# The end of a two-layer f32 block: final RMS norm in token rows instead of feature rows

**Profiler page.** One profiled execution on the slowest core, in us unless ns is written; L12 is line 12 of the kernel. 1 busy time (PEld: TensorE's weight loads), 2 busy tenths in 40 slices (PEclk: granted clock), 3 DMA queues, 4 the chain that ended last, 5 costly groups with the idle time before them and its releaser, 6 DMA issues. The chain is left out here.

```text
span 2512.1 us, 35064 instructions
## 1 busy us (share of the span) xinstructions
PE 2274.5 (91%) x14379; PEld 1175.3 (47%) x14380; DVE 736.5 (29%) x1539; ACT 299.2 (12%) x625; POOL 102.2 (4%) x122
## 2 busy tenths in 40 slices
PE   6999889799999999898789888889999788889996
PEld 4444468744444444446478753244433233234433
DVE  2423555513556564443555220000011010010011
ACT  2110341201000000111321110000000000000002
POOL 0000012102000000000021000000000000000000
PEclk8999989999999999999888989999999999999998
DMA  9324500023434343233000179999889999999884
GB/s 346 78 67 148 170 2 4 3 67 104 151 117 168 117 165 104 76 84 101 1 2 3 46 289 409 414 410 404 287 331 411 410 413 411 414 410 407 300 341 182
DMA packets 211856, 525.48 MB, mean 209 GB/s; under 512 B 35681, under 2 KB 89144, under 8 KB 211337
## 3 DMA queue, kind: packets, MB, share of 16 engines
q1 hardware_dynamic: 210841, 521.14, 55.9%
q0 software_dynamic: 880, 2.36, 0.3%
HBM read 522.39 MB, written 1.05 MB: 208 GB/s over the span
## 5 line engine op out<-in xcount | busy, mean ns | idle before, releaser
L1261 PE MATMUL bank<-hT,ring 128*128 128x512 f32 x704 | 306.6, 596 | 3.9 <-ACT hT L1519 3.9
L1404 PE MATMUL bank<-ring,work 128*64 128x512 f32 (+2 forms) x1104 | 259.4, 536 | 23.4 <-DMA ring<-in_moe_w_gate 9.0
L1309 PE MATMUL bank<-hT,ring 128*128 128x512 f32 (+1 forms) x704 | 263.6, 535 | 0.0
L2436 DVE TENSOR_TENSOR work<-work,bank 128x512 f32<-128x512 f32 (+1 forms) x42 | 26.5, 642 | 737.5 <-PE bank L1404 737.5
L1261 PEld LDWEIGHTS bank<-hT,ring 128*128 128x128 f32 x704 | 134.7, 192 | 174.4 <-issue 173.0
L1309 PEld LDWEIGHTS bank<-hT,ring 128*128 128x128 f32 x704 | 133.3, 190 | 127.4 <-issue 122.6
L1404 PEld LDWEIGHTS bank<-ring,work 128*64 128x64 f32 (+1 forms) x1104 | 103.3, 148 | 172.2 <-issue 148.0
L1430 PE MATMUL bank<-ring,work 128*64 128x512 f32 (+1 forms) x576 | 159.7, 597 | 19.0 <-DMA ring<-in_moe_w_down 19.0
L1404 PE MATMUL bank<-work 128*64 128x512 f32 (+1 forms) x576 | 160.5, 598 | 13.2 <-DMA work<-in_moe_w_up 9.3
L1271 PE MATMUL bank<-work,ring 128*128 128x512 f32 x352 | 152.7, 592 | 0.0
L1404 PE MATMUL bank<-qz,work 128*64 128x512 f32 (+2 forms) x560 | 140.4, 554 | 9.9 <-DMA qz<-in_moe_w_gate 7.2
(11 more groups left out here) (298 smaller groups left out, 2190.6 us busy)
## 6 DMA issues: line engine op xcount, KB each, us to landing
ring<-in_moe_w_down SPq DMA_DIRECT2D x144, 512.0 KB, 14.4
ring<-in_moe_w_gate SPq DMA_DIRECT2D x126, 512.0 KB, 14.1
ring<-in_moe_w_up SPq DMA_DIRECT2D x108, 512.0 KB, 13.9
work<-in_moe_w_up SPq DMA_DIRECT2D x108, 512.0 KB, 14.4
ring<-in_w_mod SPq DMA_DIRECT2D x96, 512.0 KB, 4.9
qz<-in_moe_w_gate SPq DMA_DIRECT2D x90, 512.0 KB, 14.1
work<-in_moe_w_down SPq DMA_DIRECT2D x72, 512.0 KB, 13.3
ring<-in_w_in SPq DMA_DIRECT2D x38, 512.0 KB, 5.6
```

Of the source, the lines that this page charges most:

```text
L1261: last = T.matmul(ps[2 * ft + which][:, lo:N_TOK], wide(sg + which)[:, k, ft * P:(ft + 1) * P], hT[:, k, lo:N_TOK], start=(k == 0), stop=( ...
L1309: last = T.matmul(ps[n % 4][:, t0:N_TOK], wide(s)[:, k, half * P:(half + 1) * P], hT[:, k, t0:N_TOK], start=(k == 0), stop=(k == KT - 1))
L1404: last = T.matmul(ps[bank + (0 if narrow else c)][r_, 0:w], xg[:, kt, r_], tiles[:, k, c * w:(c + 1) * w], start=(kt == 0), stop=(kt == KT ...
L2436: last = V.tensor_tensor(matok[:, c * 512:c * 512 + w], msil[:, c * 512:c * 512 + w], ps[2 + c][:, 0:w], ALU.mult)
```

**Old kernel.**

| what | us |
|---|---|
| time before, median of 3 | 2508.58 (2507.86 to 2510.08) |
| profiled execution, its own time | 2513.98 |
| span in its trace | 2512.1 |
| TensorE busy | 2274.5 (91%) |
| TensorE weight load busy | 1175.3 (47%) |
| VectorE busy | 736.5 (29%) |
| ScalarE busy | 299.2 (12%) |
| GpSimd busy | 102.2 (4%) |
| out<-hT, 1024 KB, issue to landing | 4.1 |

**Reference program.**

```python
def rms_norm(x, g):
    xf = x.astype(jnp.float32)
    y = xf * lax.rsqrt(jnp.mean(xf * xf, axis=-1, keepdims=True) + RMS_EPS)
    return (y * g.astype(jnp.float32)).astype(x.dtype)

def reference(x, c, ctx, c_ctx, ..., final_norm_g):
    for layer in range(DEPTH):            # 2 layers
        ...
        x = x + mod_x[2] * mix_x
        ...
        if layer % 2 == 0:
            x = x + mod_x[5] * swiglu(hx2, ffn_w_gate[i], ffn_w_up[i], ffn_w_down[i])
        else:
            x = x + mod_x[5] * moe_swiglu(hx2, moe_router[i], moe_w_gate[i], moe_w_up[i], moe_w_down[i])
        ...
    return rms_norm(x, final_norm_g)      # (1, 256, 1024) f32
```

**Modification.** At the end x is turned first, from xT, into four banks with the tokens on the partitions (bank 2t + half holds 512 of the 1024 features of token tile t). ScalarE squares each bank with a row sum for every token, VectorE adds the two sums of a token, ScalarE takes Ln and Exp, and VectorE multiplies each bank in one instruction by the token's root and by the weight, which GpSimd's queue has loaded as a row, broadcast to all partitions, at the start of the expert stage. Each token tile is stored by a DMA of its own once its two products are done. The two phase barriers of the old end are gone, and the load of the table with Ln and Exp stands ahead of the last barrier.

```diff
--- before.py
+++ after.py
@@ -289,6 +289,9 @@
         topi = sb("topi", [P, 2, 8], U32)
         rms_r, at = carve(0, N_TOK)
         rms_s, at = carve(at, N_TOK)
+        fin_sq, fin_sum = rms_s[:, 0:2 * TT], rms_s[:, 2 * TT:4 * TT]
+        out_rows = hT[:, 0:4, :].rearrange("p (t k) n -> p t (k n)", t=2)
+        g_rows = hT[:, 4:6, :].rearrange("p k n -> p (k n)")
 
         ident = con[:, K_ID:K_ID + P]
         ones = con[:, K_ONE:K_ONE + P]
@@ -388,6 +391,8 @@
         aT_ready, y_copied = sem("aT_ready"), sem("y_copied")
         scattered, scatter_added = sem("scattered"), sem("scatter_added")
         meta_ready = sem("meta_ready")
+        final_in, out_turned = sem("final_in"), sem("out_turned")
+        out_squared, out_summed, out_root = sem("out_squared"), sem("out_summed"), sem("out_root")
         rows_out, out_done = sem("rows_out"), sem("out_done")
 
 
@@ -611,10 +616,10 @@
                 with sp.If(p < n_over):
                     e = sp.value_load(meta[0:1, bass.ds(p + 1, 1)], min_val=0, max_val=N_EXPERTS - 1)
                     moe_pass(p + N_EXPERTS, e)
-            sp.wait_ge(rows_out, 2)
-            sp.dma_start(out[0].rearrange("(t p) n -> p t n", p=P),
-                         hT[:, 0:4, :].rearrange("p (t k) n -> p t (k n)", t=2)).then_inc(out_done, 16)
-            sp.wait_ge(out_done, 16)
+            for t in range(2):
+                sp.wait_ge(rows_out, 2 * (t + 1))
+                sp.dma_start(out[0][t * P:(t + 1) * P, :], out_rows[:, t, :]).then_inc(out_done, 16)
+            sp.wait_ge(out_done, 2 * 16)
 
 
 
@@ -1475,12 +1480,12 @@
                         with pe.If(p < n_over):
                             either(p + N_EXPERTS)
                     link.end_phase()
-            rms(SEQ, 2 * N_LAYERS)
-            link.end_phase()
-            for k in range(KT):
-                for t in range(2):
-                    T.transpose(ps[k][:, t * P:(t + 1) * P], hT[:, k, SEQ + t * P:SEQ + (t + 1) * P], ident)
-            link.end_phase()
+            for t in range(2):
+                for k in range(KT):
+                    last = T.transpose(ps[2 * t + k // 4][:, k % 4 * P:(k % 4 + 1) * P],
+                                       xT[:, k, SEQ + t * P:SEQ + (t + 1) * P], ident)
+                    if k % 4 == 3:
+                        last.then_inc(out_turned, 1)
             ended.append(link.phases)
 
 
@@ -1835,19 +1840,15 @@
                     with ac.Fori(0, EXTRA) as p:
                         with ac.If(p < n_over):
                             either(p + N_EXPERTS)
+                    logs_and_exps()
                     link.end_phase()
-            logs_and_exps()
-            rms(SEQ, 2 * N_LAYERS)
-            for k in range(KT):
-                ac.wait_ge(normed, n_normed + k + 1)
-                link(A.activation(hT[:, k, SEQ:N_TOK], hT[:, k, SEQ:N_TOK], ACT.Copy,
-                                  scale=vcol2[:, 2 * KT + k:2 * KT + k + 1]))
-            link.end_phase()
-            link.end_phase()
-            for k in range(4):
-                for t in range(2):
-                    link(A.copy(hT[:, 2 * t + k // 4, k % 4 * P:(k % 4 + 1) * P], ps[k][:, t * P:(t + 1) * P]))
-            ac.drain().then_inc(rows_out, 1)
+            for b in range(4):
+                ac.wait_ge(out_turned, b + 1)
+                A.activation(rms_r[:, :], ps[b][:, :], ACT.Square, accum_out=fin_sq[:, b:b + 1]).then_inc(out_squared, 1)
+                ac.wait_ge(out_squared, b + 1)
+            ac.wait_ge(out_summed, 1)
+            link(A.activation(fin_sum[:, 2:4], fin_sum[:, 0:2], ACT.Ln, scale=1.0 / D_MODEL, bias=eps_col))
+            A.activation(fin_sum[:, 4:6], fin_sum[:, 2:4], ACT.Exp, scale=-0.5).then_inc(out_root, 1)
             ended.append(link.phases)
 
 
@@ -2458,13 +2459,15 @@
                         with ve.If(p < n_over):
                             either(p + N_EXPERTS)
                     link.end_phase()
-            rms(SEQ, n_normed)
-            link.end_phase()
-            link.end_phase()
-            for k in range(4, KT):
-                for t in range(2):
-                    link(V.tensor_copy(hT[:, 2 * t + k // 4, k % 4 * P:(k % 4 + 1) * P], ps[k][:, t * P:(t + 1) * P]))
-            ve.drain().then_inc(rows_out, 1)
+            ve.wait_ge(out_squared, 4)
+            V.tensor_tensor(fin_sum[:, 0:2], fin_sq[:, 0:3:2], fin_sq[:, 1:4:2], ALU.add).then_inc(out_summed, 1)
+            ve.wait_ge(final_in, 16)
+            ve.wait_ge(out_root, 1)
+            for t in range(2):
+                for half in range(2):
+                    c = slice(half * 512, (half + 1) * 512)
+                    V.scalar_tensor_tensor(out=out_rows[:, t, c], in0=ps[2 * t + half][:, :], scalar=fin_sum[:, 4 + t:5 + t],
+                                           in1=g_rows[:, c], op0=ALU.mult, op1=ALU.mult).then_inc(rows_out, 1)
             ended.append(link.phases)
 
 
@@ -2564,8 +2567,9 @@
                 if not last_layer:
                     po.wait_ge(h_pool, len(POOL_TILES) * (2 * layer + 2))
                     load_rows(layer + 1)
-                link.end_phase()
-            for _ in range(2):
+                else:
+                    po.wait_ge(htok_ready, 4)
+                    po.dma_start(g_rows, a["final_norm_g"].partition_broadcast(P)).then_inc(final_in, 16)
                 link.end_phase()
             ended.append(link.phases)
```

**Estimate beforehand.** The prediction took the tail after the last expert as one serial chain with nothing overlapping: 2508.6 less 13.0 from that chain plus 0.6 for the broadcast gives 2496.2 us, range 2493.3 to 2499.8.

**After the run.** Faster: a run takes 0.52% less time than it did.

| | before | after |
|---|---|---|
| median of 20 runs, us | 2510.71 (2507.81 to 2531.27) | 2498.66 (2492.25 to 2517.17) |
| ratio, 95% interval | | 0.9948 [0.9934, 0.9962] |
| profiled execution, its own time | 2513.98 | 2499.01 |
| span in its trace | 2512.1 | 2497.2 |
| last add into x, to the end of the span | 24.8 | 11.5 |

The ratio is worth 13.1 us of 2510.71, with an interval of 9.5 to 16.6. Single runs of one kernel lie up to 25 us apart, so a step of 1 or 2 us is read in the trace and not in the times. The two spans differ by 14.9 us: 13.3 of them in the end, and most of the rest before any changed code runs (the first sum for a norm begins at 30.6 us before and at 29.2 after).

What follows compares the result with a forecast made beforehand.

Steps and rivals of the forecast that it cites:

- a gain of 13.0 in the chain: Tail after the last expert: the serial chain's end moves from 2512.1 to 2499.1 us, 13.0 less.
- nothing overlaps the end: After the last expert: weights have all arrived, and the tail is one serial chain through TensorE, ScalarE, VectorE and store.
- the first bank: Start of the new tail: turns directly follow the experts, and the first full bank stands at about 2488.9 us.
- the squares: ScalarE in the tail: four squares with row sums, about 0.83 us each, 3.3 in all, until 2492.2.
- add, Ln and Exp: After the squares: operations on one or two elements, some 0.25 to 0.3 us each, until 2493.0.
- the products: After Exp: four products from a bank at 0.75 us each, 3.0 in all, until 2496.0.
- the rest of the store: End of the tail: first half moves while VectorE makes the second, leaving 3.1 of 4.44 us, until 2499.1.
- the sixteen turns: TensorE, directly behind the experts: 0.12 us each like the experts' products, where the old turns took 3.68 at clock 0.50.
- ScalarE sets the pace of the squares: Squares in the new tail: ScalarE, not TensorE, sets their pace, about 0.83 us each.
- the table load leaves the chain: Start of the old tail: the change removes the table load of 1.28 us from the serial chain.
- The broadcast: Expert stage: the new 0.5 MB row broadcast costs at most 1.3 us at 412 GB/s, counted as 0.6.
- The rival: Expert stage: broadcast on GpSimd's queue disturbs the weight stream over 12 us, kernel about 2510; same 0.03, slower 0.02.

**Why the prediction was right.**

The measured outcome is 2498.66 us against 2510.71, 0.9948 [0.9934, 0.9962] of before, and its main cause is that the serial chain behind the last add into x shrank from 24.8 to 11.5 us, 13.3 less. The expert stage in front of it kept its length, 1007.0 us before and 1007.1 after. The prediction was 2496.2 us from a start of 2508.6, by a gain of 13.0 in the chain and a cost of 0.6. The measured median is 2.5 us higher mainly because the kernel before itself measures 2510.7 over twenty runs and not 2508.6. The predicted gain of 12.4 net stands against 12.1 between the medians, 13.1 by the ratio and 13.3 at the end of the traces; that it came so near is in part luck, since several terms were off by 0.2 to 0.6 us and not all in one direction.

What shortened the chain was taken apart by runs and rows:

- Barriers and waits, 5.9 us. With the old feature form kept and its two late barriers replaced by semaphores per tile, the end took 18.9 us. Turns and copies, which had stood behind the multiplication by the weight one after the other, then ran inside it: 4.8 us. The same edit took from ScalarE the wait on each of its own multiplications, which then took 3.31 us instead of 4.29: 1.0 us that is not the barriers'.
- The form of the norm and the rest, 7.4 us. Turned first, a token's sum of squares falls out of the squaring: 3.6 us for turns and squares, where squares and the sum over partitions on TensorE took 5.7 (some 1.5 of these 2.1 us are the granted clock, an estimate: the sum took 5.09 us at 0.72 there, and 3.62 at 1.00 where TensorE had been kept busy). Root, weight and copy out of the bank are one instruction for each bank: 2.7 us, where two passes, turn and copy took 5.4 even without barriers. The table load of 1.28 is off the chain. Two stores instead of one gave 1.35: with the output stored by one DMA the time behind the last product was 4.4 us instead of 3.05.
- The granted clock, a part of these and not a cause beside them (1.00 is the 2.4 GHz level and 0.50 the 1.2 GHz level; a value between is the mean over a stretch). The old sum ran at 0.69 and the old turns at 0.50, behind idle stretches of TensorE; the new turns ran at 1.00 and took 1.97 us instead of 3.68. With the old end kept and TensorE filled with products of constants in its gaps, the end took 22.8 us, 2.0 less than before; with both stretches at 1.00 it would be 3.5 less, an estimate. So the clock is at most about a quarter of the 13.3.

Point by point:

- That nothing overlaps the end was right. It holds for the wait of each step on the one before; the price of the barriers was not so much their own time as that they kept turns and copies out of the multiplication by the weight.
- The chain was priced at 0.7 for the first bank, 3.3 for the squares, 0.8 for add, Ln and Exp, 3.0 for the products and 3.1 for the rest of the store. The trace shows 0.75, 2.86, 0.98, 2.73 and 3.06. The squares and the products were too dear by 0.4 and 0.3, because the mean lengths of instructions on one engine were added up, and neighbours overlap: a square of 0.60 and its read of 0.19 repeat every 0.72, and products of 0.745 every 0.66. The small steps were too cheap by 0.2: their instructions took 0.65, and 0.33 passed between them, most of it from one engine to the other. The turns also began 1.09 us after the last add into x, where the old end had begun after 0.91.
- That the sixteen turns would keep the 0.12 us each of the products ahead of them was right in this trace (1.97 / 16), but it was not assured: in a kernel that broadcasts the weight row four times instead of once, and whose end is the same, they ran at 0.53 and took 3.57. That ScalarE sets the pace of the squares was right in the changed kernel, where its squares follow each other without a wait on TensorE; in that other kernel the second and third waited 0.16 and 0.17 us for their banks, and the chain grew by 0.7 us.
- The store was right to 0.1. The Trainium skill, in "DMA: Bandwidth & Descriptors", section "Anatomy of one DMA", gives for a DMA on the GpSimd path a fixed 2.0 us and the bytes over 436 GB/s, an estimate of 4.4 us for 1 MB and 3.2 for half of it; the trace of these SyncE stores agrees within 0.2, with 4.44 and 3.05 us behind the last copy or product.
- That the table load leaves the chain was right: it ended at 2486.74 us, and the turns began at 2486.82. It began 0.3 us before VectorE's last add ended, so it fits with nothing to spare; in three other kernels that norm and turn in the same way (one with a single store, two with more broadcasts), where the turns began 1.3 to 1.4 us behind the last add instead of 1.09, TensorE's own way out of the loop set the start. The Trainium skill, in "ScalarE: Activation LUTs", section "What ACT_TABLE_LOAD costs", states about 1283 ns for the load, and the profile shows the same 1283 ns. The same section adds a drain of about 1380 ns to each switch, and these traces do not show it: in the kernel before, the load ended at 2489.50 us and the first square began at 2489.51, and in the middle of that kernel a load stood between two ScalarE instructions of which one ended at 570.53 and the next began at 571.84.
- The broadcast was counted at 0.6 of at most 1.3 us, and this term was mis-sized: it is 0 within what the traces can tell. The 1.3 was worked out from the middle of the expert stage, where the transfers are busy all the time, but the broadcast is issued at 1467.8 us, beside the last loads of weights, and lands 4.1 us later. Behind those loads lies a gap: the kernel before moved next to nothing for 9 us ahead of the first expert's products (a DMA share of 0.01), and the changed one still had 0.01 from 1472 to 1478.6. What the broadcast delays moves into the gap. With four broadcasts there instead of one the stage took 1006.5 us. With eight, of which four ran beside the loads of the first expert, it took 1011.7, 5.2 more than the mean of the other traces, or 1.3 each (0.9 to 1.7 by their scatter). So the price agrees with what was worked out, and the place was not in the paid stretch.
- The rival, a disturbance of the weight stream by over 12 us, did not occur: even eight broadcasts left the kernel at 2500.89 us.

What stays open: the stage lengths come from one trace of each kernel and scatter between 1005.0 and 1008.3 us, so a cost of the single broadcast below about 1 us can't be excluded. The split into 5.9 and 7.4 us also depends on the order in which the parts are taken: the barriers were removed with the old form kept, but the row form was not put in with barriers kept, and the earlier table load was not tried alone.

**What to carry to other kernels.**

At the end of a kernel, lay out the last computation the way the output wants it first: a reduction that runs along the free axis can come out of an instruction that is needed anyway, and scale, weight and copy can be one pass. Give the steps semaphores per tile rather than a barrier, and let the store of the first part go while the second is computed. Price an added transfer where it is issued: the same 512 KB cost nothing that could be seen in a gap of the transfers, and about 1.3 us beside a busy stream.

**What the runs showed of the hardware beside this.**

- The granted clock of the turns differed between kernels that reach them in the same way, and the length of the idle stretch ahead of them does not sort them. After 2.6 us (the changed kernel), 2.8 us (the same with one store for the whole output) and 2.9 us (the same with eight broadcasts of the weight row) the sixteen turns ran at 1.00 and took 1.97, 1.97 and 1.96 us; after 2.8 us with four broadcasts of the row they ran at 0.53 and took 3.57. The chain felt only 0.7 us of the 1.6, as the squares hide the rest. The turns with one store and with eight broadcasts:

```profile
2505.07:2507.04 1.97, 1.96 (x16) 1.72 (x16) 0.00 (x0) 1.19 (x4) 0.00 (x0) 1.00 0.00 0
```

```profile
2490.16:2492.12 1.96, 1.96 (x16) 1.73 (x16) 0.00 (x0) 1.17 (x3) 0.00 (x0) 1.00 0.00 0
```

- Feeding TensorE in a gap did not help at once, in one trace: two products (1.6 us) behind 2.8 idle us ran at 0.66 and the sum behind them at 0.77, with 1.00 only after it. Six products in the same place (4.4 us) had the sum at 1.00, but cost more than they gave.
- Single runs of the same kernel lie between 2507.8 and 2531.3 us before and 2492.3 and 2517.2 after, about twice the effect of the whole change, so a step of 1.4 us is read from the trace here.
